# Low halves of five weight units by an accumulating DMA instead of VectorE

**Trace summary.** The page is one execution under the profiler, slowest core; times in us unless marked ns, Lnnn a source line. Parts: engine busy times, 40 slices in busy tenths (PEclk is TensorE's granted clock), DMA queues, the critical chain, the costliest instruction groups (busy, mean ns, idle before and its releaser), DMA issues.

```text
span 730.8 us, 11800 instructions
## 1 busy us (share of the span) xinstructions
PE 719.0 (98%) x4347; PEld 638.7 (87%) x4347; DVE 511.4 (70%) x913; ACT 331.2 (45%) x538; POOL 150.8 (21%) x164
## 2 busy tenths in 40 slices
PE   8999999999999999999999999999999999999995
PEld 7889888888888987888899899999999998888884
DVE  3424288797778784765798589999898885223576
ACT  3413377567767776432425154444444443313500
POOL 2608081512334431000000212222222210000000
PEclk9999999999999999999999999999999999999998
DMA  8524315203011204634541132333233334232202
GB/s 254 172 90 128 104 62 162 66 1 98 19 58 59 58 1 115 231 115 155 194 113 58 57 106 72 111 115 115 72 100 115 115 112 153 81 115 92 80 30 86
DMA packets 57459, 73.82 MB, mean 101 GB/s; under 512 B 3888, under 2 KB 44368, under 8 KB 57296
## 3 DMA queue, kind: packets, MB, share of 16 engines
q1 hardware_dynamic: 57280, 72.32, 30.9%
q0 software_dynamic: 144, 1.05, 0.7%
HBM read 70.21 MB, written 2.10 MB: 99 GB/s over the span
## 4 chain that ended last, share of the span: by engine, by line
PE 92%; DVE 4%; ACT 2%; issue 1%; DMA 1%; SPq 0%; DVEq 0%; ACTq 0%
PE ps L1628 83%; PE ps L1640 4%; PE ps L1636 2%; PE ps L1637 2%; ACT prob L874 1%; DVE prob L1287 1%; DVE ptl L1068 1%; DMA arena<-in_x 1%; DVE wl L1068 0%; DVE prob L1241 0%; ACT wh L683 0%; PE ps L1793 0%; PE ps L1794 0%; DVE rinv L1238 0%; DVE rinv L1237 0%
## 5 line engine op out<-in xcount | busy, mean ns | idle before, releaser
L1628 PE MATMUL ps<-wh,xh 128*128 128x512 f32 (+1 forms) x376 | 145.0, 386 | 0.1
L1628 PE MATMUL ps<-wh,xl 128*128 128x512 f32 (+1 forms) x376 | 143.5, 382 | 0.0
L1628 PE MATMUL ps<-wl,xh 128*128 128x512 f32 (+1 forms) x376 | 143.3, 381 | 0.0
L1628 PE MATMUL ps<-xh,wh 128*128 128x256 f32 (+1 forms) x416 | 135.3, 325 | 0.0
L1628 PE MATMUL ps<-xh,wl 128*128 128x256 f32 (+1 forms) x416 | 131.8, 317 | 0.0
L1628 PE MATMUL ps<-xl,wh 128*128 128x256 f32 (+1 forms) x416 | 131.6, 316 | 0.0
L1058 DVE TENSOR_TENSOR wl<-stage,wh 128x2048 fp32r<-128x2048 f32 (+1 forms) x28 | 63.8, 2277 | 92.2 <-ACT wh L689 64.2
L1628 PE MATMUL ps<-ath,wl 128*128 128x256 f32 (+1 forms) x280 | 86.1, 307 | 0.0
L1628 PE MATMUL ps<-atl,wh 128*128 128x256 f32 (+1 forms) x280 | 86.1, 307 | 0.0
L1628 PE MATMUL ps<-ath,wh 128*128 128x256 f32 (+1 forms) x280 | 86.1, 307 | 0.0
L1628 PEld LDWEIGHTS ps<-xh,wl 128*128 128x128 f32 x416 | 79.3, 191 | 5.5
(11 more groups left out here) (285 smaller groups left out, 1349.7 us busy)
## 6 DMA issues: line engine op xcount, KB each, us to landing
stage<-in_w_in SPq DMA_DIRECT2D x28, 512.0 KB, 4.6
stage<-in_w_ffn_gate SPq DMA_DIRECT2D x22, 512.0 KB, 4.8
stage<-in_w_ffn_up SPq DMA_DIRECT2D x22, 512.0 KB, 4.5
stage<-in_w_ffn_down SPq DMA_DIRECT2D x22, 512.0 KB, 3.6
stage<-in_w_out SPq DMA_DIRECT2D x8, 512.0 KB, 4.6
arena<-in_x SPq DMA_DIRECT2D x8, 256.0 KB, 5.9
stage<-in_w_in SPq DMA_DIRECT2D x8, 256.0 KB, 6.2
stage<-in_w_branch_nsa SPq DMA_DIRECT2D x4, 512.0 KB, 6.9
```

The source lines that it names most:

```text
L1628: return pe.matmul(out, (sh, sh, sl)[i], (mh, ml, mh)[i], start=start and i == 0, stop=stop and i == 2)
```

**Timings so far.**

| | before |
|---|---|
| time, median of 3 | 733.11 us |
| span of the profiled execution | 730.8 us |
| its own time | 732.52 us |
| TensorE busy over the span | 719.0 us (98%) |
| VectorE busy | 511.4 us (70%) |
| ScalarE busy | 331.2 us (45%) |
| GpSimd busy | 150.8 us (21%) |
| 150 to 285 us: TensorE busy | 133.16 of 135 us |
| 150 to 285 us: VectorE busy | 108.19 us |
| 150 to 285 us: ScalarE busy | 95.79 us |
| transposes of `prob`, 150 to 290 us: idle before them | 0.6 us, for GpSimd's scaling |
| accumulating DMAs in the kernel | 1 |
| TensorE's granted clock, 150 to 285 us | 1.00 of full speed |

**Computes.**

```python
proj = h @ w_in[l]
q, k_c, v_c, k_s, v_s, k_w, v_w, nsa_gl, u, v, merge_gl = jnp.split(proj, splits, axis=-1)
...
o_nsa = native_sparse_attention(q, k_cmp, v_cmp, k_sel, v_sel, k_win, v_win, gates, ...)
o_sgu = spatial_gating(u, v, ln_sgu_g[l], ln_sgu_b[l], w_spatial[l], b_spatial[l])
g_nsa, g_sgu = jnp.split(jax.nn.sigmoid(merge_gl), 2, axis=-1)
merged = g_nsa * (o_nsa @ w_branch_nsa[l]) + g_sgu * (o_sgu @ w_branch_sgu[l])
mix = merged @ w_out[l]
h = layer_norm(DEEPNORM_ALPHA * h + mix, ln1_g[l], ln1_b[l])
ffn = (jax.nn.silu(h @ w_ffn_gate[l]) * (h @ w_ffn_up[l])) @ w_ffn_down[l]
h = layer_norm(DEEPNORM_ALPHA * h + ffn, ln2_g[l], ln2_b[l])
```

**Change tried.** Five units (the four last merge units and the first branch unit) get their low half in another way. At each of the unit's two split steps ScalarE rounds one half of the unit (1024 of the 2048 numbers of each partition) into `wh`, and then writes the negated high part into `wl`: `wl = -1 * stage[half]`, rounded as it is stored. GpSimd, one step later, starts an accumulating DMA `wl += stage`. The sum is the remainder that rounding left. VectorE no longer writes these low halves; seven steps after the first split step it waits for both DMAs and clears a one-element tile, to raise the count `w_lo` that later units are ordered by. TensorE waits for each half's DMA before the pieces that read it (pieces 0 to 7 and 8 to 15), and the load of the next unit into `stage0` waits for both.

```diff
-        QUARTERS = [[] for _ in range(N_STEPS + 3)]
+        HALVES = [[] for _ in range(N_STEPS + 3)]
+        LANDED = [[] for _ in range(N_STEPS + 4)]
         for v in range(N_FILL - 1):
             end = next(i for i in range(N_STEPS + 3) if fills_done(i + 1) >= 2 * v + 2)
-            for quarter in range(4):
-                at = end - end % 3 + 2 + 3 * (quarter // 2)
-                QUARTERS[min(at, N_STEPS + 2)].append((U_FILL0 + v + 2, quarter))
+            at = end - end % 3 + 2
+            for half in range(2):
+                HALVES[min(at + 3 * half, N_STEPS + 2)].append((U_FILL0 + v + 2, half))
+            LANDED[min(at + 7, N_STEPS + 3)].append(U_FILL0 + v + 2)
...
+            def load_behind(u, parts):
+                for half in low_in:
+                    sp.wait_ge(half, low_count(u - 1))
+                for dst, src in parts:
+                    sp.dma_start(dst, src).then_inc(w_arrived[0], 16)
...
-                load(u, 0, rows8(w_in_d, 0, C_MERGE + 256 * (2 + v)), u if v else None)
+                rows = rows8(w_in_d, 0, C_MERGE + 256 * (2 + v))
+                if v > 2:
+                    load_behind(u, rows)
+                else:
+                    load(u, 0, rows, u if v else None)
...
-            load(U_BRANCH, 0, nsa_rows(0), U_BRANCH)
+            load_behind(U_BRANCH, nsa_rows(0))
...
+                for u, half in HALVES[i - 1] if i else ():          # GpSimd
+                    part = slice(1024 * half, 1024 * half + 1024)
+                    pool.wait_ge(fill_neg, 2 * (u - U_FILL0 - 2) + half + 1)
+                    pool.dma_start(wl[:, u % 2, part], stage[0][:, part], accum_op=ALU.add).then_inc(low_in[half], 16)
...
-                for u, quarter in QUARTERS[i]:                      # ScalarE
-                    if quarter == 0:
+                for u, half in HALVES[i]:
+                    if half == 0:
                         act.wait_ge(w_arrived[0], arrived(u)[1])
                         act.wait_ge(w_used, u - 1)
-                    part = slice(512 * quarter, 512 * quarter + 512)
-                    last = act.copy(wh[:, u % 2, part], stage[0][:, part])
-                    last.then_inc(quarter_hi if quarter < 3 else w_hi, 1)
+                    part = slice(1024 * half, 1024 * half + 1024)
+                    rounded = hi(wh[:, u % 2, part], stage[0][:, part])
+                    if half:
+                        rounded.then_inc(w_hi, 1)
+                    act.mul(wl[:, u % 2, part], stage[0][:, part], -1.0).then_inc(fill_neg, 1)
...
-            def lo_quarter(u, quarter):                             # VectorE
-                if quarter < 3:
-                    dve.wait_ge(quarter_hi, 6 + 3 * (u - U_FILL0 - 2) + quarter + 1)
-                else:
-                    dve.wait_ge(w_hi, u + 1)
-                part = slice(512 * quarter, 512 * quarter + 512)
-                last = lo(wl[:, u % 2, part], stage[0][:, part], wh[:, u % 2, part])
-                if quarter == 3:
-                    last.then_inc(w_lo, 1)
+            def all_landed(u):
+                dve.wait_ge(w_hi, u + 1)
+                for half in low_in:
+                    dve.wait_ge(half, low_count(u))
+                dve.memset(landed[:, :], 0.0).then_inc(w_lo, 1)
...
+                elif u >= U_FILL0 + 2:                              # TensorE, merge_piece
+                    if piece in (0, KD // 2):
+                        pe.wait_ge(low_in[piece // (KD // 2)], low_count(u))
                 elif piece == (KD // 2 if u == U_MERGE0 else 0):
                     pe.wait_ge(w_lo, u + 1)
```

More of the change, by code:

```diff
@@ L175, in build_layer @@
         vrs = sb("vrs", [P, 4, MT], fp32, first)
+        landed = sb("landed", [P, 1], fp32, first)
         first.close()
@@ L376, in build_layer @@
         second_neg, second_in = sem("second_neg"), sem("second_in")
+        fill_neg, low_in = sem("fill_neg"), [sem("low_in0"), sem("low_in1")]
         rows_out = sem("rows_out")
@@ L405, in fills_done, with low_count @@
             return FILL_AT[i] // KD
-        QUARTERS = [[] for _ in range(N_STEPS + 3)]
+        HALVES = [[] for _ in range(N_STEPS + 3)]
+        LANDED = [[] for _ in range(N_STEPS + 4)]
         for v in range(N_FILL - 1):
             end = next(i for i in range(N_STEPS + 3) if fills_done(i + 1) >= 2 * v + 2)
-            for quarter in range(4):
-                at = end - end % 3 + 2 + 3 * (quarter // 2)
-                QUARTERS[min(at, N_STEPS + 2)].append((U_FILL0 + v + 2, quarter))
+            at = end - end % 3 + 2
+            for half in range(2):
+                HALVES[min(at + 3 * half, N_STEPS + 2)].append((U_FILL0 + v + 2, half))
+            LANDED[min(at + 7, N_STEPS + 3)].append(U_FILL0 + v + 2)
+        def low_count(u):
+            return 16 * (u - U_FILL0 - 1)
         class Steps:
@@ L641, in _ @@
                                        ALU.add).then_inc(o_lo, 1)
+            for u, half in HALVES[N_STEPS + 2]:
+                part = slice(1024 * half, 1024 * half + 1024)
+                pool.wait_ge(fill_neg, 2 * (u - U_FILL0 - 2) + half + 1)
+                pool.dma_start(wl[:, u % 2, part], stage[0][:, part], accum_op=ALU.add).then_inc(low_in[half], 16)
             def mix_first(n, b, again=True):
@@ L879, in _ @@
                     f_out += 1
-                for u, quarter in QUARTERS[i]:
-                    if quarter == 0:
+                for u, half in HALVES[i]:
+                    if half == 0:
                         act.wait_ge(w_arrived[0], arrived(u)[1])
                         act.wait_ge(w_used, u - 1)
-                    part = slice(512 * quarter, 512 * quarter + 512)
-                    last = act.copy(wh[:, u % 2, part], stage[0][:, part])
-                    last.then_inc(quarter_hi if quarter < 3 else w_hi, 1)
+                    part = slice(1024 * half, 1024 * half + 1024)
+                    rounded = hi(wh[:, u % 2, part], stage[0][:, part])
+                    if half:
+                        rounded.then_inc(w_hi, 1)
+                    act.mul(wl[:, u % 2, part], stage[0][:, part], -1.0).then_inc(fill_neg, 1)
             for k in range(4):
@@ L1291, in _ @@
                     first_fill(i - 3)
-                if i >= 1:
-                    for u, quarter in QUARTERS[i - 1]:
-                        lo_quarter(u, quarter)
+                for u in LANDED[i]:
+                    all_landed(u)
                 if 2 <= i < N_STEPS + 2:
@@ L1311, in _ @@
                     weigh_cmp(i)
-            for u, quarter in QUARTERS[N_STEPS + 2]:
-                lo_quarter(u, quarter)
+            for u in LANDED[N_STEPS + 3]:
+                all_landed(u)
             for k in range(4):
```

**Forecast.** The prediction took TensorE to bound the kernel where the change acts; 733.1 us plus 2.4 us for the late load less 0.5 us for hidden extra and relief gave about 735.0 us, stated as 734.8 us, between 732.6 and 737.2 us.

**Outcome.** Change in run time: +0.76%.

The changed kernel takes 738.12 us, the median of 4 runs (737.27 to 738.77), beside 732.92 us for the kernel before (732.45 to 733.17, 4 runs). The ratio is 1.0076, with a 95% interval of 1.0064 to 1.0088: 0.76% slower, and above the predicted range of 732.6 to 737.2 us. The profiled execution took 737.27 us, with a span of 735.5 us.

What follows compares the result with a forecast made beforehand.

Steps and rivals of the forecast that it cites:

- TensorE bounds this stretch and waited little for VectorE, so the relief can win a microsecond at most: 150 to 285 us: TensorE busy 133.16 us, waiting 1.2 us for low halves; relief wins about a microsecond at most.
- ScalarE gets 9 to 10 us more, in blocks of 2.1 us: At split steps: ten roundings of about 1.05 us plus ten similar negations, 2.1 us blocks where 1.14 us stood.
- ScalarE's idle time after most blocks hides nearly all of it; together with the relief, -0.5 us: After most blocks: 0.5 to 1 us of ScalarE idling hides nearly all extra; VectorE's relief shortens the chain; together -0.5 us.
- The unit split at steps 32 and 35 finds its load missing, and TensorE loses 2.4 us: Shared stage buffer: load arrives near 237.5 us, ScalarE stands 3.7 us from 233.81 us, TensorE loses about 2.4 us.
- The other units have room for DMA and load: Units split nine steps apart: enough room for the accumulating DMA and the next load; no term in the total.
- The sum: Whole kernel: 733.1 + 2.4 - 0.5 = about 735.0 us, with 734.8 us given as the prediction.

**Why the prediction was wrong.**

**Main cause.** The change is slower because ScalarE, not VectorE, sets when the attention steps' results come. Ten negations of 1.06 us were put in front of its probability roundings and exponentials. With everything else of the change kept and only the accumulating DMA removed, the kernel took 735.55 us; with the negations removed too, 732.17 us: 3.4 us for the negations. The second part is a late load: the next weights could be loaded into the stage buffer only after the accumulating DMA, and ScalarE stood 2.37 us for them. With the two last units split three steps later that wait was gone, and the changed kernel's 738.12 us became 736.01 us, 2.1 us. What was won, VectorE's 13.6 us of subtractions, is worth about 0.5 us (732.17 us against 732.69 us, ratio 0.9995, interval 0.9985 to 1.0004). The 3.4 us were measured with VectorE relieved and the 0.5 us without the negations; what the relief is worth beside the negations is not shown. With the negations added to the kernel before and VectorE not relieved, the time was 740.29 us, but there VectorE also had to wait for each negation.

**TensorE bounds this stretch and waited little for VectorE, so the relief can win a microsecond at most.** Right: 0.5 us, with an interval that includes no change at all.

**ScalarE gets 9 to 10 us more, in blocks of 2.1 us.** Right: the ten negations take 10.6 us, the roundings 10.5 us instead of 11.4, so 9.7 us more.

**ScalarE's idle time after most blocks hides nearly all of it; together with the relief, -0.5 us.** This is the step that failed. The term should have been about +3 us: -0.5 us of relief and +3.4 us of negations, which the forecast put at nearly nothing. (A block is ScalarE's work for a unit at one of its two split steps: 1.14 us before, about 2.0 us after.) Idle times of 0.5 to 1 us behind the blocks were read from the timeline of 205 to 262 us alone, and do not hold for most: only five of the ten have 0.46 us or more, the block of the late load with 0.73 us among them. ScalarE's timeline in the kernel before (start us, length us, operation, idle before) shows what follows the nine others:

```profile
171.47 0.37 ACT L692 CAST pth<-ps 128x256 fp32r<-128x256 f32 x1
...
177.71 0.37 ACT L692 CAST pth<-ps 128x256 fp32r<-128x256 f32 x1
...
192.00 0.59 ACT L692 CAST pth<-ps 128x512 fp32r<-128x512 f32 x1 [0.28 <-PE ps L1640]
...
199.35 0.59 ACT L692 CAST pth<-ps 128x512 fp32r<-128x512 f32 x1
...
215.70 1.08 ACT L692 CAST pth<-ps 128x512 fp32r<-128x512 f32 x2 [1.09 <-PE ps L1640]
...
225.82 1.07 ACT L692 CAST pth<-ps 128x512 fp32r<-128x512 f32 x2 [0.46 <-PE ps L1640]
...
245.57 1.07 ACT L692 CAST pth<-ps 128x512 fp32r<-128x512 f32 x2 [0.59 <-PE ps L1640]
...
262.39 0.85 ACT L692 CAST pth<-ps 128x512 fp32r<-128x512 f32 x2
...
270.91 0.86 ACT L692 CAST pth<-ps 128x512 fp32r<-128x512 f32 x2 [0.79 <-PE ps L1640]
```

There is no idle time behind three of the first four and 0.28 us behind the other. Here the next rounding was already waiting for ScalarE, so about two thirds of the 0.9 us by which each block grew went into the chain. The lag, by which GpSimd's scaling of the probabilities starts later than in the kernel before, grew by 0.6, 0.9, 0.5 and 0.5 us (with 0.1 us regained between), 2.4 us in all by 202 us. The lag of the kernel without the accumulating DMA grows in the same way, so DMA traffic is not its cause.

The later blocks follow the same order. With 1.09 us of idle time behind it a block added nothing, with 0.46 and 0.59 us each added 0.3 us, with none behind it the block at 261 us added 0.5 us, and with 0.79 us behind it the last one gave 0.2 us back. That the lag of a block without idle time is not the whole 0.9 us is not explained by these rows.

**The unit split at steps 32 and 35 finds its load missing, and TensorE loses 2.4 us.** Right in place and mechanism; the size is near by luck, for two errors cancel. The first: ScalarE was to stand 3.7 us and stood 2.37 us. From the end of the negation to the arrival of the load 11.2 us were forecast (226.3 to 237.5 us), and 10.0 us passed (228.14 to 238.17 us), with 4.57 us for the accumulating DMA where 5.5 us had been taken from one of twice the size (8.8 us). That the whole stage was some 2 us late shortened nothing, as it moved the negation and the rounding alike. The second: the probability roundings behind it were to come 3.9 us later, of which TensorE would hide 1.5 us. They came 4.40 us later than before (240.09 against 235.69 us), of which 2.21 us were there behind the block before it (228.03 against 225.82 us), so this block added 2.2 us, and TensorE hid none of it: the lag grew by 2.2 us, and the run with later splits gave 2.1 us back.

The Trainium skill, page "DMA: Bandwidth & Descriptors", section "Anatomy of one DMA — SWDGE (gpsimd) path", gives a fit for a DMA that GpSimd issues: 2.0 us and the bytes over 436 GB/s. For 512 KB an estimate by that page is 3.2 us. The traces have 4.6 us for 512 KB (median of ten) and 8.8 us for the one accumulating DMA of 1 MB, so here the measurement decides: the time nearly doubles with the size, and these two figures leave some 0.4 us for a fixed part. By the page's fit, as an estimate, the wait would have been 1.4 us shorter.

**The other units have room for DMA and load.** Right: ScalarE waits for no other load.

**The sum.** 2.4 - 0.5 gave +1.9 us and 735.0 us; the forecast of 734.8 us lies 0.2 us lower, for which no term stands. Measured are 2.1 us for the late load, 3.4 us for the negations, -0.5 us for the relief: 5.0 us of the 5.2 us by which the kernel became slower (5.4 us, if 738.12 is counted from the 732.69 us that the kernel before took beside the other runs). What is left then is the 0.46 us between the kernel with later splits and the one without accumulation (736.01 against 735.55 us); whether that is the transfers or the shifted steps is open.

**What to carry to other kernels.**

When work moves to an engine with a low average load, read its idle time at each place where the work will stand, not at a few of them: ScalarE was 45% busy over the span but 71% in the attention steps (95.8 of 135 us), and had no idle time behind four of the ten blocks. When a transfer is put between a buffer's last reader and its next load, add both landing times and compare them with the shortest distance between two uses, not the usual one. And before relieving an engine, ask what it will wait for then: relieved of the subtractions, VectorE stood 10.1 us for ScalarE's roundings of the probabilities where it had stood 4.3 us (165 to 290 us), and the kernel gained about 0.5 us.

The Trainium skill, page "Perfetto Trace Analysis", section "Optimization Strategies", says to optimize the engines that block the critical path when the matmul engine waits. The runs agree in that TensorE waited only 1.2 us for VectorE's low halves, and relief of VectorE gave about 0.5 us. A caution: the chain of work that ended last in the kernel before has VectorE at 4% and ScalarE at 2% of the span, yet the load put on ScalarE cost 3.4 us.

**What the runs showed of the hardware.**

An accumulating DMA from one part of the on-chip memory to another took 4.5 to 6.1 us for 512 KB (median 4.6) in ten issues and 8.8 us for 1 MB, and GpSimd was held for 0.9 us by each issue. No slowing of TensorE beside it shows from 180 to 195 us: with and without it, TensorE was busy 14.42 and 14.47 us of these 15 us, at a granted clock of 1.00 both times.
